# Another order of plain groups and seven-product pairs in the first quad of each down stretch of the MLP

## The edit

The list becomes a pair of lists, one for each quad of a phase. The second is the list of before. In the first, the plain tiles 3, 4 and 5 of both output chunks come first, and the three pairs of seven products are parted by one plain tile each (tile 6, then tile 7 of the first chunk) where two stood; the tail is as before. The number of tiles, loads and matmuls stays.

```diff
-QUAD_ORDER = ([("n", 0, j) for j in (3, 4, 5)] + [("n", 1, 3)] + [(c, 0, 0) for c in "abpq"] +
-              [("n", 1, j) for j in (4, 5)] + [(c, 0, 1) for c in "abpq"] + [("n", 0, j) for j in (6, 7)] +
-              [(c, 0, 2) for c in "abpq"] + [("n", 1, j) for j in (6, 7)])
+QUAD_ORDER = (([("n", c, j) for c in range(2) for j in (3, 4, 5)] + [(c, 0, 0) for c in "abpq"] + [("n", 0, 6)] +
+               [(c, 0, 1) for c in "abpq"] + [("n", 0, 7)] + [(c, 0, 2) for c in "abpq"] + [("n", 1, j) for j in (6, 7)]),
+              ([("n", 0, j) for j in (3, 4, 5)] + [("n", 1, 3)] + [(c, 0, 0) for c in "abpq"] +
+               [("n", 1, j) for j in (4, 5)] + [(c, 0, 1) for c in "abpq"] + [("n", 0, j) for j in (6, 7)] +
+               [(c, 0, 2) for c in "abpq"] + [("n", 1, j) for j in (6, 7)]))
...
-        for kind, c, j in (TWO_ORDER if last and q else QUAD_ORDER):
+        for kind, c, j in (TWO_ORDER if last and q else QUAD_ORDER[q]):
...
-                for y, (kind, c, j) in enumerate(QUAD_ORDER):
+                for y, (kind, c, j) in enumerate(QUAD_ORDER[q]):
```

## What the kernel has to compute

```python
hn = rms_norm(h, norm_mlp_w[l])
h = h + jnp.square(jax.nn.relu(hn @ w_up[l])) @ w_down[l]
return rms_norm(h, norm_final_w)
```

## Where the time went without the edit

| | |
|---|---|
| time, median of three runs (lowest to highest) | 2026.34 us (2026.1 to 2029.11) |
| the profiled execution: its own time; its span in the profile | 2029.81 us; 2028.1 us |
| granted TensorE clock, share of full | 0.999 |
| TensorE matmuls, busy | 2008.5 us, 99% of the span, 9330 instructions |
| VectorE busy | 1501.5 us, 74% |
| ScalarE busy | 1095.9 us, 54% |
| loads of `w_down` | 128 of 512 KB, median 4.9 us from issue to landing |

### Its profile

The page is one execution under the profiler, slowest core; times in us unless marked ns, Lnnn a source line. Parts: engine busy times, 40 slices in busy tenths (PEclk is TensorE's granted clock), DMA queues, the critical chain, the costliest instruction groups (busy, mean ns, idle before and its releaser), DMA issues.

```text
span 2028.1 us, 25969 instructions
## 1 busy us (share of the span) xinstructions
PE 2008.5 (99%) x9330; PEld 1655.7 (82%) x9330; DVE 1501.5 (74%) x1923; ACT 1095.9 (54%) x1533; POOL 277.9 (14%) x415
## 2 busy tenths in 40 slices
PE   9999999999999999999999999999999999999998
PEld 7888888888888888788888788888888888878886
DVE  5766868777765688886678877766886797697686
ACT  5444555555553576674567644555555554555554
POOL 4001111111010133331033310110000000100000
PEclk9999999999999999999999999999999999999999
DMA  8757666666657666666666677676666666666764
GB/s 259 222 173 216 194 190 197 189 196 191 183 181 229 186 193 191 195 195 209 177 186 197 192 237 244 215 222 216 199 210 215 197 211 203 215 200 203 230 206 150
DMA packets 203018, 411.52 MB, mean 203 GB/s; under 512 B 15296, under 2 KB 15648, under 8 KB 201488
## 3 DMA queue, kind: packets, MB, share of 16 engines
q1 hardware_dynamic: 188944, 364.75, 57.9%
q0 software_dynamic: 13776, 44.96, 7.7%
q10 hardware_dynamic: 176, 0.20, 0.0%
HBM read 379.91 MB, written 2.16 MB: 188 GB/s over the span
## 4 chain that ended last, share of the span: by engine, by line
PE 86%; DVE 6%; ACT 2%; DMA 2%; issue 1%; DVEq 1%; POOL 0%; ACTq 0%; POOLq 0%
PE acc L349 18%; PE acc L351 17%; PE acc L350 17%; PE acc L1155 8%; PE acc L1157 8%; PE acc L1156 8%; DVE lo L2132 2%; DVE lo L313 1%; DMA XTOK<-W 1%; PE x L1066 1%; PE tr L1015 1%; DMA raw<-w_in 1%; PE tr L384 1%; PE x L998 1%; ACT hi L307 1%
## 5 line engine op out<-in xcount | busy, mean ns | idle before, releaser
L313 DVE TENSOR_TENSOR lo<-raw,hi 128x1024 fp32r<-128x1024 f32 x434 | 532.2, 1240 | 267.5 <-ACT hi L307 260.9
L307 ACT ACTIVATE hi<-raw 128x1024 fp32r<-128x1024 f32 x434 | 452.1, 1057 | 329.8 <-PE acc L351 272.6
L349 PE MATMUL acc<-hi,LAh 128*128 128x512 f32 x1344 | 535.3, 398 | 3.2 <-DVE lo L313 2.8
L351 PE MATMUL acc<-hi,LAl 128*128 128x512 f32 x1344 | 524.3, 390 | 0.0
L350 PE MATMUL acc<-lo,LAh 128*128 128x512 f32 x1344 | 523.5, 390 | 0.0
L1545 ACT ACTIVATE hi<-raw 128x1024 fp32r<-128x1024 f32 x253 | 253.2, 1020 | 153.1 <-PE acc L1157 119.8
L2132 DVE TENSOR_TENSOR lo<-raw,hi 128x1024 fp32r<-128x1024 f32 x253 | 292.1, 1176 | 54.5 <-ACT hi L1545 51.6
L349 PEld LDWEIGHTS acc<-hi,LAh 128*128 128x128 f32 x1344 | 252.3, 188 | 58.8 <-issue 7.6
L351 PEld LDWEIGHTS acc<-hi,LAl 128*128 128x128 f32 x1344 | 252.2, 188 | 54.1
L350 PEld LDWEIGHTS acc<-lo,LAh 128*128 128x128 f32 x1344 | 252.5, 188 | 51.2 <-issue 1.4
L1155 PE MATMUL acc<-hi,LBh 128*128 128x512 f32 x512 | 199.2, 389 | 0.0
(11 more groups left out here) (423 smaller groups left out, 2475.0 us busy)
## 6 DMA issues: line engine op xcount, KB each, us to landing
raw<-w_in SPq DMA_DIRECT2D x304, 512.0 KB, 4.3
raw<-w_up SPq DMA_DIRECT2D x128, 512.0 KB, 4.1
raw<-w_down SPq DMA_DIRECT2D x128, 512.0 KB, 4.9
raw<-w_proj_ssm SPq DMA_DIRECT2D x64, 512.0 KB, 4.4
raw<-w_proj_nsa SPq DMA_DIRECT2D x32, 512.0 KB, 4.7
raw<-w_out SPq DMA_DIRECT2D x32, 512.0 KB, 5.4
W<-acs_rows POOLq DMA_DIRECT2D x8, 1024.0 KB, 6.6
W<-TB POOLq DMA_DIRECT2D x48, 128.0 KB, 4.3
```

Source lines behind the costliest of these rows:

```text
L307: act.activation(hi[:, sl, :, :], raw[:, sl, :, :], ACT.Copy).then_inc(s_hi, 1)
L313: dve.tensor_tensor(lo[:, sl, :, :], raw[:, sl, :, :], hi[:, sl, :, :].bitcast(F32), ALU.subtract).then_inc(s_lo, 1)
L349: pe.matmul(o, xh, wh, start=(k == 0), stop=False)
L351: x = pe.matmul(o, xl, wh, start=False, stop=(k == KT - 1))
```

## A guess before measuring

The prediction took TensorE to set the time, a matmul every 0.227 us. Per phase its terms were -1.3 us for the removed wait and +1.4 us for pair stalls, nothing in sum: 2026.6 us, range 2022.0 to 2031.5.

## Timing with the edit

The edit hardly moved the run time (+0.42%).

The changed kernel takes 2036.28 us (median of six runs, 2034.14 to 2037.32) against 2027.17 us of the kernel before in the same sessions: a ratio of 1.0042, 95% interval 1.0032 to 1.0052. By that ratio it is slower by about 8.5 us (6.5 to 10.5), where no change was forecast and 2031.5 us was the upper end.

The account below looks back on a forecast made before the run.

Parts of the forecast that it names:

- The wait that the change was to remove: At the first seven products' last tile, TensorE's four waits go: 4 x 1.32, about 5.3 us, the most it can give.
- The pace of the pairs: Between first-quad pairs, low part to landing 4.3 plus VectorE's 4.3 makes 8.6 us, 1.1 us too slow against 7.5.
- its rival: Landings take 5 us or more, pairs stall 2.7 us a phase, about 2032 us; slower by over 0.2% had 0.20.
- The slack: At the second pair, b's first low part at 1434.3 leaves slack hiding most of the lag, 0.3 us of stall.
- the sum ended at the first quad's last pair: Per phase, -1.3 for the removed wait and +1.4 for second and third pair stalls make nothing; no second-quad term.

## Looking back

### Why the prediction was wrong

**The main cause of the slowdown is loads that start late.** The second load of a pair, its tile `b`, must wait until the low part of the pair before is done, because its raw slot (one of four) is only then free. That was so in the old order too, but there two plain tiles between the pairs left time for the landing, and the profile lists no wait of VectorE for it. With one plain tile VectorE sat idle for it, and in the first phase went on 4.0 and 4.4 us behind its issue. Shrinking these loads in the changed kernel from 512 to 64 KB, 16 of 128 rows (they then land in 2.3 us), took its stalls at the second and third pair from 7.39 to 1.08 us and its time from 2036.28 to 2029.96 us. Shrinking also the two loads of the second quad that wait for the third pair's slots gave 2026.22 us, no longer slower than the kernel before. In the kernel before, shrinking the pairs' loads changed nothing (2027.82 us).

**The wait that the change was to remove: right.** The forecast was that tile `q` of the first pair is late because its split queues behind the turned rows, at 1.3 us a phase. Moving only that take-over one slot back, in the old order, took 0.26% off (2023.20 us). The change removed most of it too: the stall of the first pair fell from 1.26 to 0.29 us a phase, 3.9 us of the 5.3 forecast.

**The pace of the pairs: right in kind, low in size.** The forecast was 8.6 us from pair to pair by the landing of the load, against 7.5 for TensorE; the trace of the first phase shows 8.8 and 8.3. The landings that VectorE waited for did not take the 5 us or more that the forecast named as its rival. From this pace the forecast took 0.3 us of stall at the second pair and 1.1 at the third. Measured are 1.06 and 0.79 a phase, 7.4 us in all instead of 5.6. Two things were left out. The slack was smaller: by the forecast's own times VectorE ends the first pair's `b` 0.1 us behind TensorE's first matmul of that pair (1434.3 against 1428.79 + 5.44), and it ended 0.7 us behind in two phases (1434.41 against 1433.71 in the first) and 1.2 in the others. The take-over of the turned rows, which hangs at a fixed slot, now stood ahead of `b`'s sums in VectorE's queue; with five plain tiles first and a single gap next, it stood behind `b`, the load went out early, and the second pair stalled 0.1 us a phase instead of 1.06. And a pair stops at more than one place, each stop with a small restart of its own (below).

**The step that failed: the sum ended at the first quad's last pair.** The forecast took the second quad, whose list did not change, to cost what it cost before. It stalls 1.49 us a time instead of 0.42, 3.2 us in three phases, almost half of the 6.7 us by which the stalls grew. Before the change VectorE was 0.8 us ahead of TensorE when the third pair began; after it, 1.5 us behind. The loads of the second quad's first two tiles wait for just those slots, and shrinking them as well took the stall to 0.67 us. With one short gap instead of two (five plain tiles first, then gaps of one and two) the second and third pair hardly stalled (0.51 us in all), and the second quads still stalled 3.30 us, 2.0 more than before the change: a lead that is lost without any stall is paid for later, here 20 us later.

By place, in us over the four phases, the stalls changed by -3.9 (first pair; forecast -5.3), +4.2 (second; 1.2), +3.2 (third; 4.4) and +3.2 (second quads; nothing), 6.7 in all where the forecast's terms make 0.3. The MLP grew by 7.3 us in the traces, the times by 8.5 (6.5 to 10.5). The runs of the kernel before lie 3.6 us apart among themselves (2026.10 to 2029.74), and from trace to trace the MLP, with the same instructions ahead of it, starts anywhere from 1328.6 to 1331.7 us; so the 1.2 us between these two is within the scatter. The 0.25 us a time by which the second quads stall more than before even with all these loads small was not traced to a cause.

The Trainium skill describes such a sight in Perfetto Trace Analysis, section Optimization Strategy: the same gap again and again on an engine that should be saturated can mean that there are too few buffers for the next tile. The traces agree with the sight: 1.46, 1.51 and 1.49 us in the second quads of three phases, and it is the raw slot that the late load waits for. A fifth raw slot was not tried, so that it would help is not shown.

### What to carry to other kernels

When work is packed more densely, follow the ring of buffers through it: a load that waits for a slot freed by the step just before has its landing time on the path of that step, so the step takes landing plus processing, whatever the engines' busy shares are. Count on past the stretch that was edited, until the helper engine has its old lead back; a lead lost without a stall is still a debt. And where a wait comes from the order in one engine's queue, move that item (one slot gave 0.26% here) before reordering the work of all.

### What the runs showed of the hardware

After a stall the next matmul too starts late. Timeline of TensorE in the second pair after the change:

```profile
1442.60 0.39 PE L1174 MATMUL acc<-hi,LAl 128*128 128x512 f32 x1
1443.30 0.50 PE L1172 MATMUL acc<-hi,LSh 128*128 128x512 f32 x1 [0.32 <-DVE lo L2134]
1443.64 0.40 PE L1173 MATMUL acc<-lo,LSh 128*128 128x512 f32 x1
1443.88 0.40 PE L1174 MATMUL acc<-hi,LSl 128*128 128x512 f32 x1
1444.44 0.50 PE L1172 MATMUL x<-hi,LSh 128*128 128x512 f32 x1 [0.16 <-DVE lo L2134]
1444.78 0.39 PE L1173 MATMUL x<-lo,LSh 128*128 128x512 f32 x1
```

The start steps are 0.70, 0.34, 0.24, 0.56 and 0.34 us where 0.227 is usual. The wait of "0.32" is a loss of 0.47 us, and the matmul behind it loses another 0.11; the same 0.11 us (0.107 to 0.115) follows each stall of over 0.13 us in the MLP of all eight traces. By this figure a wait that is split into many stops costs 0.11 us more for each of them than one long stop; no run tested that by itself.
